# Eight-core hybrid decoder step: the static plan also keeps release times of scratch buffers, with one short hop between engines

## The edit

Each step may now name engine parts that wait for a shared buffer (`TAKES`), and parts whose end frees one (`FREES`); the planner holds a part back to the time at which the buffer is free. All four hops become 0.05 us. GpSimd's part of `vh` gets a pause of 0.35 us ahead of it, which occupies no engine. The step in which an idle plan advances keeps its size of 1.0 us, now by the name `TICK`. No instruction's form is edited; the order on each engine and the number of `keep` matmuls follow from the plan.

```diff
@@ -308,7 +308,7 @@
     "r0": "P1.8", "r1": "A.85|V.1", "rx": "V.75", "v0": "P1.8", "v1": "A.85|V.1", "vx_": "V.75 G.8",
     "j0": "A.8", "j1": "V1.45|G1.7", "jb": "P.3", "j2": "V1.42|G1.4", "j3": "V1.35",
     "wt": "P.52", "vt": "A.76", "wa": "P.35", "va": "V.71", "wn": "P.22", "vn": "V.43", "wr": "P.75", "vr": "A1.1", "vs": "V.77",
-    "cx": "P.33", "vx": "A.26", "cu": "P.2", "vu": "A.26", "ch": "P.26", "vh": "V.59|G.57", "cy": "P.25",
+    "cx": "P.33", "vx": "A.26", "cu": "P.2", "vu": "A.26", "ch": "P.26", "vh": "V.59|D.35 G.57", "cy": "P.25",
     "sx0": "A1.07", "sx1": "P.65 A.26", "sx2": "P.26 A.28", "sx3": "P.2 A.26", "sx4": "P.78", "sx5": "V.75|G1.17", "sxb": "P.65", "sxc": "V1.4", "sx6": "V.07",
     "e0": "P1.8|A.56", "e1": "P1.2|A.55", "e2": "A.6", "e3": "P.35", "e4": "A1.12", "e5": "V2.3",
     "a0": "P1.8", "a1": "P1.8|A.68", "a2": "P1.8|V.72", "a3": "P1.8|A1.3", "a4": "V2.81",
@@ -319,7 +319,8 @@
 }
 WAYS = {k: [[(x[0], float(x[1:])) for x in way.split()] for way in w.split("|")] for k, w in WAYS.items()}
 SETS = dict([(k, LN_EXP) for k in ("nfin", "p4", "k3", "e4", "d3")] + [(k, SILU_TANH) for k in ("lorb", "pt", "e1", "a3", "m1", "vz")])
-HOPS = dict(P=0.2, A=0.13, V=0.15, G=0.15)
+HOPS = dict(P=0.05, A=0.05, V=0.05, G=0.05)
+TICK = 1.0
 DRAIN = 0.0
 BANKT = 0.01
 FENCES = ("init", "even", "wopen", "evenout", "oddload", "evenload", "odd", "finish")
@@ -333,6 +334,14 @@
 STRETCH, BUSY = 3.4, 2.2
 SHARE = dict([(k, 0.45) for k in ("wt", "wa", "wn", "wr")] + [(k, 0.3) for k in ("cx", "cu", "ch", "cy", "sx1", "sx2", "sx3", "sx4")])
 KEEP, KEPT = 0.08, 0.055
+
+
+TAKES = {"nsq": ("A", "b"), "nmm": ("P", "ps"), "k2": ("A", "b0"), "j1": ("V", "b1"), "lora": ("AV", "qs"), "k1": ("AV", "qs"), "r1": ("AV", "qs"),
+         "v1": ("AV", "qs"), "cx": ("P", "px"), "sx2": ("P", "px"), "cy": ("P", "py"), "sx4": ("P", "py"), "vh": ("V", "Hp"), "a1": ("A", "g0"),
+         "a2": ("V", "g2"), "a3": ("A", "g1"), "e0": ("A", "g0"), "e1": ("A", "g1"), "e2": ("A", "g2"), "sx0": ("A", "g0"), "sx5": ("VG", "g1 g2")}
+FREES = {"nmm": ("P", "b"), "ks": ("P", "b0"), "jb": ("P", "b1"), "lora": ("V", "qs"), "kx": ("V", "qs"), "rx": ("V", "qs"), "vx_": ("V", "qs"),
+         "vh": ("VG", "px Hp"), "sx3": ("A", "px"), "e0": ("A", "py"), "nfin": ("V", "ps"), "a4": ("V", "g0 g1 g2"), "e5": ("V", "g0 g1 g2"),
+         "sx4": ("P", "g0"), "sxb": ("P", "g1 g2")}
 
 
 class Plan:
@@ -354,6 +363,7 @@
         self.busy = {x: [] for x in "AVG"}
         self.floor = dict.fromkeys("AVG", 0.0)
         self.ended = 0.0
+        self.freed = {}
         self.lock = None
         self.shifting = False
         self.tables = LN_EXP
@@ -392,6 +402,10 @@
 
     def step(self, k, since=0.0, small=False, **kw):
 
+        parts, held = TAKES.get(k, ("", ""))
+        held = max([since] + [self.freed.get(name, 0.0) for name in self.names(held, kw)])
+        if "P" in parts:
+            since = held
         work = sum(w for way in WAYS.get(k, ()) for x, w in way if x == "P") * (0.3 if small else 1)
         if work:
             self.keep(since + HOPS["P"])
@@ -402,10 +416,16 @@
         self.steps.append(kw)
         ends = [since]
         kw["at"] = {}
+        done = {}
         for way in WAYS.get(k, ()):
             t = since
             for x, w in way:
                 w = 0.3 * w if small else w
+                if x == "D":
+                    t += w
+                    continue
+                if x in parts:
+                    t = max(t, held)
                 if x == "P":
                     start = max(t + HOPS[x], self.at[x])
                     self.at[x] = start + w
@@ -413,6 +433,7 @@
                 else:
                     start, t = self.fit(x, t + HOPS[x], w, SETS.get(k) if x == "A" else None)
                 kw["at"].setdefault(x, start)
+                done[x] = t
             ends.append(t)
         t = max(ends)
         for x in "AVG":
@@ -422,8 +443,15 @@
             for x in "AVG":
                 end = max([kw["at"][x]] + [b for a, b, f in self.busy[x]])
                 kw["at"][x] = self.floor[x] = end
+        parts, frees = FREES.get(k, ("", ""))
+        for j, name in enumerate(self.names(frees, kw)):
+            self.freed[name] = done[parts[min(j, len(parts) - 1)]]
         kw["t"] = self.ended = t
         return kw
+
+    def names(self, text, kw):
+
+        return ["b%d" % (kw["kk"] % 2) if name == "b" else kw["ps"][0] if name == "ps" else name for name in text.split()]
 
     def fit(self, x, t, w, funcs):
 
@@ -515,9 +543,9 @@
                 break
         else:
             for x in P.at:
-                P.at[x] += 1.0
+                P.at[x] += TICK
             P.idle += 1
-            assert P.idle < 4000, len(live)
+            assert P.idle < 100000, len(live)
 
 
 def until(P, *tests):
```

## The computation

```python
def wkv7_scan(r, decay, k, v, kk, a, S0):
    def step(S, inp):
        r_t, w_t, k_t, v_t, kk_t, a_t = inp
        sa = jnp.einsum('bhij,bhj->bhi', S, -kk_t)
        S = (S * w_t[:, :, None, :] + sa[..., None] * (kk_t * a_t)[:, :, None, :]
             + v_t[..., None] * k_t[:, :, None, :])
        return S, jnp.einsum('bhij,bhj->bhi', S, r_t)
    ...

def reference(x_prompt, x_sample, ...):
    for layer in range(DEPTH):
        hp = rmsnorm(xp, norm_w[layer])
        hs = rmsnorm(xs, norm_w[layer])
        if layer % 2 == 0:
            op, c1, s1, w1 = even_layer(hp, z_conv, z_shift, z_wkv, *ew)
            osm, c2, s2, w2_ = even_layer(hs, state_conv[i], state_shift[i], state_wkv[i], *ew)
        else:
            op, p1, _ = odd_layer(hp, z_pool, 0, *ow)
            osm, p2, v2 = odd_layer(hs, state_pool[i], PAST_LEN, *ow)
        xp = xp + op
        xs = xs + osm
    ...
```

## Where the time went without the edit

| what | value |
|---|---|
| times of three runs | 2251.7, 2333.54, 2393.03 us; median 2333.54 us |
| the profiled execution | 2250.02 us, its span 2249.0 us |
| spans of the eight cores | 2237.9 to 2249.0 us |
| mean granted TensorE clock by core | 0.923 to 0.928 of full speed |
| busy, TensorE / VectorE / ScalarE / GpSimd | 1884.6 / 1360.3 / 1249.2 / 367.1 us (84 / 60 / 56 / 16%) |
| chain of waits that ended last, by engine | TensorE 55%, VectorE 15%, ScalarE 14%, issue 12%, DMA 2% |
| ScalarE table loads | 189, 242.5 us |

### Profiler output for the unedited kernel

How to read it: one execution, slowest core, us unless ns; L and a number is a source line. 1 busy time by engine, 2 the same in 40 slices (tenths; PEclk the granted TensorE clock), 3 DMA queues, 4 the chain that set the end, 5 groups by cost and what they waited for, 6 DMA issues and landing times.

```text
span 2249.0 us, 63954 instructions; the slowest of 8 cores (2237.9 to 2249.0 us)
## 1 busy us (share of the span) xinstructions
PE 1884.6 (84%) x23311; PEld 1135.2 (50%) x23311; DVE 1360.3 (60%) x2669; ACT 1249.2 (56%) x2591; POOL 367.1 (16%) x474
## 2 busy tenths in 40 slices
PE   3788777888888798899989888788788889889998
PEld 1355555656545554444444555565554465444444
DVE  1565566556666646767556566654655664586666
ACT  3665677645666635552346566664566564566223
POOL 0012222223212200000002222322212221000000
PEclk8999898888998899999999899987898999999999
DMA  8120000110101255441461100110010033444207
GB/s 186 48 39 2 16 3 17 32 39 30 21 2 21 40 167 154 112 103 22 144 155 20 21 2 2 25 38 31 29 30 2 2 58 124 134 130 120 49 17 231
DMA packets 66741, 135.88 MB, mean 60 GB/s; under 512 B 9728, under 2 KB 21248, under 8 KB 62848
## 3 DMA queue, kind: packets, MB, share of 16 engines
q1 hardware_dynamic: 60384, 94.80, 13.3%
q0 software_dynamic: 6048, 36.98, 9.6%
HBM read 126.69 MB, written 42.04 MB: 75 GB/s over the span
## 4 chain that ended last, share of the span: by engine, by line
PE 55%; DVE 15%; ACT 14%; issue 12%; DMA 2%; SPq 1%; DVEq 0%; ACTq 0%; POOL 0%; POOLq 0%
PE p L1136 33%; PE p L1158 3%; DVE hT L1744 3%; ACT L1438 3%; PE p L1395 2%; ACT work L1464 2%; PE p L1230 2%; PE p L1241 2%; PE p L1367 1%; PE py L1158 1%; ACT work L1454 1%; PE p L1249 1%; DVE work L2034 1%; ACT work L1566 1%; PE px L1284 1%
## 5 line engine op out<-in xcount | busy, mean ns | idle before, releaser
L1136 PE MATMUL p<-hT,ws 128*128 128x512 bf16 (+2 forms) x4176 | 815.0, 351 | 68.3 <-DVE hT L1744 22.4
L1136 PEld LDWEIGHTS p<-hT,ws 128*128 128x128 bf16 x4176 | 380.5, 102 | 427.0 <-issue 128.5
L1438 ACT ACT_TABLE_LOAD x189 | 242.5, 1283 | 4.5 <-PEq L2264 1.1
L1475 ACT ACTIVATE work<-work 128x512 bf16<-128x512 f32 (+1 forms) x200 | 106.2, 560 | 131.2 <-DVE work L1753 37.2
L1158 PE MATMUL p<-cb 128*128 128x128 bf16 x1884 | 156.0, 249 | 4.0 <-issue 1.3
L2142 POOL TENSOR_TENSOR Hp<-Hsum,eend 128x128 f32<-128x128 f32 x128 | 64.9, 507 | 535.7 <-DVE Hsum L1875 529.5
L1158 PEld LDWEIGHTS p<-cb 128*128 128x128 bf16 x1884 | 137.9, 113 | 19.3 <-issue 11.3
L1136 PE MATMUL p<-yTa,ws 128*128 128x512 bf16 (+1 forms) x640 | 145.8, 351 | 0.0
L1136 PE MATMUL p<-yTb,ws 128*128 128x512 bf16 (+1 forms) x640 | 145.4, 350 | 0.0
L1454 ACT ACTIVATE work<-p,prm 128x512 f32<-128x512 f32 (+1 forms) x130 | 81.6, 628 | 103.1 <-PE p L1136 66.5
L1557 ACT CAST work<-p 128x512 bf16<-128x512 f32 (+1 forms) x168 | 97.1, 581 | 65.3 <-PE p L1230 64.6
(11 more groups left out here) (192 smaller groups left out, 3614.2 us busy)
## 6 DMA issues: line engine op xcount, KB each, us to landing
xd<-work SPq DMA_DIRECT2D x96, 256.0 KB, 2.3
work<-xd SPq DMA_DIRECT2D x96, 256.0 KB, 6.9
work<-xT SPq DMA_DIRECT2D x64, 256.0 KB, 8.0
ws<-w_even POOLq DMA_DIRECT2D x14, 1024.0 KB, 9.6
ws<-w_odd POOLq DMA_DIRECT2D x14, 1024.0 KB, 10.3
yT<-work SPq DMA_DIRECT2D x32, 256.0 KB, 2.9
ws<-w_even POOLq DMA_DIRECT2D x8, 768.0 KB, 8.9
Hs<-swkv SPq DMA_DIRECT2D x8, 512.0 KB, 3.6
```

The source lines that it names most:

```text
L1136: ins = mm(M.ps[ps[0]][:, cols], lhsT=M.WS[slot[0]][:, w0 + k * 128:w0 + (k + 1) * 128], rhs=src(k, sl), start=k == 0, stop=k == 7)
L1438: e.add_instruction(mybir.InstLoadActFuncSet(name=M.nc.get_next_instruction_name(), engine=mybir.EngineType.Activation, act_func_set_id=fu ...
L1475: A(out=M.b[k % 2][:, 0:n], in_=M.xb[tb % 2][:, k, 0:n], func=AF.Square).then_inc(*B.on("act_norm", ("sq",) + s["b"]))
```

## Timing with the edit

The kernel now needs 0.81% less time.

The changed kernel takes 0.9919 of the time before (95% interval 0.989 to 0.9947): 2230.26 to 2235.6 us in three of its four executions, against 2248.15 and 2251.7 us. The medians of all executions (2233.43 us against 2292.62 us) hold some in which one die ran at a lower clock; the ratio leaves those out. The profiled execution has a span of 2230.2 us, 2249.0 us before.

The account below looks back on a forecast made before the run. The prediction took the kernel to be bound by the order of its work, with waits passing through TensorE, ScalarE and VectorE. From 2250 us, less 35 for better order, plus 15 for short hops, it forecast 2230 us, within 2170 to 2295.

Parts of the forecast that it names:

- The release times take away about half of 71 us of waits at the recurrence, 35 us: TensorE's waits on the recurrence and its sample state: better order, with fewer blocked queue heads, removes about half, 35 us.
- The four waits: TensorE's waits on the recurrence and its sample state, 22.5 + 18.7 + 15.5 + 14.6 = 71 us.
- The short hop returns to each chunk too early and adds 15 us: Recurrence, 128 chunks: some five passages each planned 0.1 to 0.2 us short; 64 to 128 us at most, counted as 15.
- The passages, 0.25 us to ScalarE and 0.14 us back: Real passages between TensorE and ScalarE, read as 0.25 us there and 0.14 us back, against 0.05 us planned.
- Filler falls with the planned gaps: TensorE's filler, 1884 matmuls in free banks, 156 us: fewer expected, mostly in otherwise idle time, so no gain counted.
- The risk for the granted clock: TensorE: fewer filler matmuls were given a small risk for the granted clock, with no time put on it.
- The sum, 2250 - 35 + 15 = 2230 us: Whole kernel: 2250 us, less 35 us of waits, plus 15 us for short hops, gives 2230 us.

## Review

### Why the time moved as it did, and where the prediction failed

The change gave 0.8% (ratio 0.9919, interval 0.989 to 0.9947), and the main cause is the shorter hop, the delay that the planner charges ahead of each step of TensorE. With that one number put back to 0.2 us and all the rest of the change kept, the kernel took 1.0164 of the time before (1.0143 to 1.0185). With it alone shortened in the kernel of before it took about 0.998, which by itself cannot be told from no gain. Over eleven plans, those with a long TensorE hop (0.19 to 0.21 us) took 1.000 to 1.016, those with a short one (0.05 or 0.07 us) 0.985 to 0.998. The effect is plainest in the two stretches of the recurrence on one core: they shrank by 52 us from the kernel with the hop put back to the changed one (1311.7 to 1259.6 us), and by 33 us where the hop alone was shortened in the kernel of before (1306.9 to 1273.9 us). The hops ahead of the other three engines give nothing that shows: with all four hops shortened, and nothing else, the kernel took 0.9964, beside 0.998 with TensorE's alone. That the group with the short hop is faster is shown; how much of the 0.8% of this one plan the hop gave is not.

Other differences between the plans do not sort them so. Kernels with 199 table loads of ScalarE took 0.985, 0.992 and 1.015. The filler, matmuls whose results nobody reads, numbers 2677 to 3171 in the short-hop plans and 3024 to 3462 in the long-hop ones: the groups overlap, but a share of filler in the difference is not excluded over all plans. The mean granted clock was lowest with the hop put back (0.917 to 0.927 by core) and nearly as low with the short hops alone (0.917 to 0.924), a kernel faster than before.

How the hop can do that is in the planner. `lay`, the loop that picks the next step, calls each stream with `P.since = max(s.t, now)`, where `now` is TensorE's own clock in the plan, and `step` then starts TensorE's part no sooner than `since + HOPS["P"]`. So each step that begins on TensorE pays the hop, also one whose inputs had long been there. Counting in the plan itself, that is 2118 steps, all of them: 2118 x 0.2 = 424 us of planned delay before, 106 us after. The plan's clock ended at 2486 us before and ends at 2252 us after, where the chip took 2246 and 2230 us on the same core. On the chip, a step whose inputs are there can follow without such a gap. In the timeline before, the last matmul of `ch` and the first two of the decay's projection, the next step (columns: start us, duration us):

```profile
400.13 0.19 PE L1285 MATMUL px<-U,work 64*64 64x64 bf16 x1
...
400.26 0.23 PE L1169 MATMUL p<-lora,lora_s 64*128 64x128 bf16 x2
```

The second starts before the first has drained. A plan that spaces TensorE's steps 0.2 us too far apart places the parts of the other engines against a wrong clock, and their results then come late relative to TensorE's real stream. The count and the one-number experiments are shown; that last sentence, from the wrong clock to single waits, is argued. In the recurrence of one core TensorE was idle for 223 us before and 204 us after, and busy 28 us less, in part because work moved ahead of it.

Point by point:

- **The release times take away about half of 71 us of waits at the recurrence, 35 us.** This step failed. Release times alone, with the old hops, took 1.0062 (1.005 to 1.0074), slower. At hops of 0.05 us, without the pause ahead of GpSimd's part, the kernel took 0.9951 with them and 0.9964 without (intervals overlapping), at 0.07 us 0.9849 both with and without. The pause added last took 0.9951 to 0.9919, with intervals that overlap too. The four waits themselves went from 71.3 to only 62.6 us. I had taken the waits of TensorE on the recurrence's copies for blocking by wrongly placed steps, and no row showed that a shared buffer ended them.
- **The short hop returns to each chunk too early and adds 15 us.** This step failed in its sign. I took the hop for a passage between two engines, five to a chunk, and priced it there; the code charges it on every step of TensorE. The short hops alone, without release times and pause, took 0.9964 (0.9952 to 0.9975), faster. The time of a single chunk does not decide either: over the 128 chunks of core 1, a chunk lasts on average 4.62 us from the first matmul of `cx` to the end of the copy that makes the next chunk's state `Hb` before, and 4.43 us after. But it lasts 4.32 us with the release times alone and 4.27 us with TensorE's hop put back, both slower kernels, and 4.68 us with that hop alone shortened.
- **The passages, 0.25 us to ScalarE and 0.14 us back.** The second was right: the median from a copy's end to the next matmul is 0.14 us. The first was read from a chunk in which ScalarE had other work. The matmuls ended at 403.46, an activation of 0.37 us began at 403.45, and the copy at 403.71 stood behind it in ScalarE's order:

```profile
403.45 0.37 ACT L1454 ACTIVATE work<-p,prm 128x128 f32<-128x128 f32 x1
403.71 0.27 ACT L1576 CAST U<-px 128x128 bf16<-128x128 f32 x1
```

In the kernel of before the passage is 0.10 us in the median of the 128 chunks of core 1, and the same in the 75 of them that found ScalarE free. In the timeline after, the matmuls of `cu` end at 403.09 and ScalarE starts on them at 403.18:

```profile
402.84 0.25 PE L1303 MATMUL px<-X,work 64*64 64x64 bf16 x4 [0.41 <-ACT X L1604]
...
403.18 0.27 ACT L1604 CAST U<-px 128x128 bf16<-128x128 f32 x1 [0.48 <-PE px L1303]
...
403.59 0.22 PE L1312 MATMUL px<-work 64*64 64x64 bf16 x2 [0.17 <-ACT U L1604]
```

- **Filler falls with the planned gaps.** It did not: 3047 matmuls before, 3106 after. Whether fewer would bring nothing was not tried, and it is not what decided: the kernel with the hop put back has 3104 of them and is 2.5% slower. The risk for the granted clock did not come about: 0.923 to 0.928 by core before, 0.926 to 0.931 after.
- **The sum, 2250 - 35 + 15 = 2230 us**, lies beside the 2230 to 2236 us measured, but as two wrong terms whose errors cancel: a gain of 35 us where there is none, and a loss of 15 us where the gain is.
- **What the sum had no term for.** The time scatters with the order of such a plan. All hops at 0.07 in place of 0.05 us took 0.9849 in place of 0.9919; all hops of the kernel before longer by 0.01 us took 1.015, shorter by 0.01 us 1.004. The 0.8% of this change is therefore one draw out of a group whose mean is also about 0.8% below before, and the kernel of before is itself the fastest of the five with a long hop, whose mean is 1.008. That the number came out near the forecast is luck. And the shorter recurrence (its two stretches 1306.9 to 1259.6 us, 47 us) was largely paid for elsewhere: it began 15 us later, and the stretch between the recurrences grew by 12 us and the tail by 4.

Order decides here because each engine keeps the order it was given. The Trainium skill states this for the hardware ("PSUM — Partial Sum Buffer", section "Engine vs sequencer instructions"): the queues of ScalarE, VectorE and GpSimd are strictly first in, first out, and TensorE's matmuls start and complete in program order. No run here tests that rule by itself; the eleven profiled executions fit it, as instructions of the same forms took 2220 to 2293 us when only their order, the filler and the table loads differed.

### What to carry to other kernels

In a planner, look at where a latency is charged before asking how large it is: a hop belongs on a step that truly waits for another engine, and here it fell on all 2118 steps of TensorE. Compare the plan's total with the chip's (2486 against 2246 us here) as a first check of the model, but do not rank plans by it: the plan of this change ends earliest of all (2252 us), and the plans with hops of 0.07 us, the fastest on the chip, end at 2275 and 2283 us. And when the output of a change is a new static order, time several neighbours with a meaningless nudge; a difference within their scatter (here 0.4 to 1.5% for nudges of 0.01 or 0.02 us) says nothing of the feature. Release times looked like a sound idea; they gave nothing clear of the noise in two matched pairs and stood 0.6% to the bad in a third, which is within that scatter.

### What the hardware showed

In the median of the 128 chunks of core 1, the passage from the end of TensorE's matmuls to the start of ScalarE's copy is 0.10 us, to VectorE 0.18 to 0.19 us, and from the end of ScalarE's copy to TensorE 0.14 us, the same in all eleven kernels within 0.02 us. TensorE's ends in a trace are modelled, and the Trainium skill says why ("Perfetto Trace Analysis", section "Tensor Engine Instruction (MATMUL, LD_WEIGHTS)"): the end is computed from the instruction's size, while the semaphore is raised once PSUM has acknowledged the write. The passages out of TensorE that the trace shows are thus less certain than those into it.

A new order also changes the number of table loads of ScalarE: 189 before, 199 after, 217 with TensorE's hop put back, each 1283 ns. The Trainium skill gives the same figure for the load itself ("ScalarE: Activation LUTs", section "What ACT_TABLE_LOAD costs"), and the trace agrees with it to the nanosecond. The same sentence of the skill adds a drain of about 1380 ns, 2.66 us in all for each switch, and there the trace differs: for 162 of the 188 loads on core 1 before that stand between two activations, the next activation starts 1.31 us after the one ahead of the load has ended.
